# Norm rows loaded by SyncE, and other ring places for the experts' weights and the front's chunk

## What was changed

Slots 0, 1 and 2 of the experts lie at units 6 to 8, 0 to 2 and 3 to 5. The front's chunk lies in units 4 and 5 and is loaded first, ahead of all experts of its layer. PE multiplies it right behind the router's product, ahead of its wait for the choice of experts; VectorE adds its bias behind the choice, ahead of the first normed tile. The two norm rows of the second layer are issued by SP ahead of the experts, and no longer by ScalarE. Key and value pages of the attention trade their halves of the ring, and the places of the overflow block's weights, of the pairs and of `kv` move along.

```diff
+SLOT_UNIT = [6, 0, 3]
+FRONT_UNIT = 4
+PAIR_UNIT = [4, 6, 0, 2]
+OVER_UNIT = SLOT_UNIT[1]
...
         def key_page(j):
+            return ring[:, j // 2, j % 2 * D:(j % 2 + 1) * D]
+
+        def value_page(j):
             return ring[:, 4 + j // 2, j % 2 * D:(j % 2 + 1) * D]
-
-        def value_page(j):
-            return ring[:, j // 2, j % 2 * D:(j % 2 + 1) * D]
...
             def moe(l):
-                wr.at(0)
+                wr.at(FRONT_UNIT)
+                wr.take(("ada", FRONT_ADA[l]), 2, last_use(late, FRONT_ADA[l]))
+                wr.at(SLOT_UNIT[0])
                 for e in range(NE):
-                    if e == 2:
-                        wr.at(7)
-                        wr.take(("ada", FRONT_ADA[l]), 2, last_use(late, FRONT_ADA[l]))
-                        wr.at(6)
                     wr.take(("gate_up", l, e), 2, (h_full, NE * l + e + 1))
                     wr.take(("down", l, e), 1, (y_full, NE * l + e + 1))
 
             moe(0)
-            for n, unit in zip(OVER_ADA, (7, 0)):
+            for n, unit in zip(OVER_ADA, (SLOT_UNIT[2], SLOT_UNIT[0])):
...
             for half in range(2):
+                wr.take(("fox_k", half), 2, (s_full, PAGES * (DB - 1) + 4 * half + 4), loads=0)
+            for half in range(2):
                 wr.take(("fox_v", half), 2, (fo_full, GROUPS), loads=0)
-            for half in range(2):
-                wr.take(("fox_k", half), 2, (s_full, PAGES * (DB - 1) + 4 * half + 4), loads=0)
             wr.take(("fox_sc",), 1, (fo_full, GROUPS), loads=0)
-            wr.at(4)
+            wr.at(0)
             for j in range(2):
                 wr.take(("fox_wo", j), 2, last_use(lin, ("fox_wo", j, 2)))
...
             def load_experts(l):
+                load_ada(FRONT_ADA[l])
                 for e in range(3):
-                    if e == 2:
-                        load_ada(FRONT_ADA[l])
                     free_units(("gate_up", l, e))
                     load_expert(l, e, e)
                     free_units(("down", l, e))
...
             load_linear(("fox_wo", 1), W["fox_w_o"], 1)
+            wait(sp, "pt_full", 5 * DB)
+            wait(sp, "o_prompt_done", GROUPS)
+            for i, w in enumerate((W["ln_g"], W["ln_b"])):
+                sp.dma_start(ln[:, i, :], dram(w[1, 0], w[1, 0].offset, [[0, P], [1, D]]))\
+                  .then_inc(sem("gate_loaded"), 16)
             load_experts(1)
...
@@ ScalarE, ahead of the second layer's front
-            wait(act, "pt_full", 5 * DB)
-            load_norm(1, 0)
             moe_front(1)
...
@@ VectorE
             def moe_front(l):
                 dve.wait_ge(sem("router_loaded"), 16 * (2 + 3 * l))
                 choose(l)
+                add_ada(FRONT_ADA[l])
                 normed_tile(2 * l, 0)
...
                 for e in range(3):
                     rows_wanted(e, e)
-                add_ada(FRONT_ADA[l])
                 norm_rest(l)
...
@@ PE
                 route(2).then_inc(signal("router_full"), 1)
+                lin.wait_drained(pe, ("fox_wo" if l else "gla_wo", 1, 2))
+                ada(FRONT_ADA[l])
                 wait(pe, "chosen", l + 1)
...
-                lin.wait_drained(pe, ("fox_wo" if l else "gla_wo", 1, 2))
-                ada(FRONT_ADA[l])
                 wait(pe, "tab2_ready", l + 1)
```

More of the change, by code:

```diff
@@ L353, in hybrid_trunk_step @@
         sh_down = ln
-        ov_down = ring[:, 5, :].rearrange("p (f n) -> p f n", f=2)
+        ov_down = ring[:, OVER_UNIT + 2, :].rearrange("p (f n) -> p f n", f=2)
         cursor[0] = moe_end
         y_pairs = [carve(4 * D, 4, D) for _ in range(2)]
-        y_pairs += [ring[:, 2 * n:2 * n + 2, :].rearrange("p a (j n) -> p (a j) n", n=D) for n in range(4)]
+        y_pairs += [ring[:, n:n + 2, :].rearrange("p a (j n) -> p (a j) n", n=D) for n in PAIR_UNIT]
         diag = uT[:, :, :].rearrange("p c n -> p (c n)")
@@ L426, in hybrid_trunk_step @@
         moe_act = ["sigmoid_ready", "selT_ready"] + ["sh_silu", "sh_hT_ready", "sh_out"] * 3
-        moe_dve = ["chosen", "tab2_ready", "index_ready", "ada_added", "over_ready", "weighed"]
+        moe_dve = ["chosen", "ada_added", "tab2_ready", "index_ready", "over_ready", "weighed"]
         moe_dve += ["sh_hidden"] * 3 + ["diag_ready", "over_listed", "over_placed"]
@@ L540, in plan @@
             moe(0)
-            for n, unit in zip(OVER_ADA, (7, 0)):
+            for n, unit in zip(OVER_ADA, (SLOT_UNIT[2], SLOT_UNIT[0])):
                 wr.at(unit)
                 wr.take(("ada", n), 2, last_use(late, n))
-            wr.at(0)
             for n in range(2, 6):
+                wr.at(PAIR_UNIT[n - 2])
                 by_pe = (sem("pairs_half"), n // 2 + 1) if n % 2 == 0 else last_use(lin, ("comb", 0, n // 2))
                 wr.take(("pairs", n), 2, [(sem("pairs_used"), n + 1), by_pe], loads=0)
+            wr.at(4)
             for j in (2, 3):
                 wr.take(("kv", j), 2, last_use(lin, ("kv", j, 2)))
+            wr.at(0)
             for j in range(2):
                 wr.take(("kv", j), 2, last_use(lin, ("k", 4 * j + 3)))
+            wr.at(4)
             for j in range(2):
@@ L677, in load_expert @@
             def load_expert(l, e, s):
-                sp.dma_start(ring[:, 3 * s:3 * s + 2, :].rearrange("p a n -> p (a n)"),
+                at = SLOT_UNIT[s]
+                sp.dma_start(ring[:, at:at + 2, :].rearrange("p a n -> p (a n)"),
                              W["exp_w"][l, ds(e, 1)].rearrange("o p n -> p (o n)")[:, 0:2 * UNIT])\
-                  .then_inc(unit_full[3 * s], 16)
+                  .then_inc(unit_full[at], 16)
             def load_down(l, e, s):
-                sp.dma_start(ring[:, 3 * s + 2, :],
+                at = SLOT_UNIT[s] + 2
+                sp.dma_start(ring[:, at, :],
                              W["exp_w"][l, ds(e, 1)].rearrange("o p n -> p (o n)")[:, 2 * UNIT:3 * UNIT])\
-                  .then_inc(unit_full[3 * s + 2], 16)
+                  .then_inc(unit_full[at], 16)
             def load_experts(l):
+                load_ada(FRONT_ADA[l])
                 for e in range(3):
-                    if e == 2:
-                        load_ada(FRONT_ADA[l])
                     free_units(("gate_up", l, e))
@@ L1301, in load_over_weights @@
                     e = act.value_load(ov_e[0:1, ds(j, 1)], min_val=0, max_val=NE - 1)
-                    act.dma_start(ring[:, 3:6, :].rearrange("p a n -> p (a n)"),
+                    act.dma_start(ring[:, OVER_UNIT:OVER_UNIT + 3, :].rearrange("p a n -> p (a n)"),
                                   W["exp_w"][l, ds(e, 1)].rearrange("o p n -> p (o n)")).then_inc(sem(f"over_w{l}"), 16)
@@ L2442, in one @@
                     pe.wait_ge(sem("xT_ready"), e + (base + 1))
-                    pe.wait_ge(unit_full[3 * s], (i + loads[0][s]) * 16)
-                    gu = ring[:, 3 * s:3 * s + 2, :].rearrange("p a (k n) -> p k a n", n=FE)
+                    at = SLOT_UNIT[s]
+                    pe.wait_ge(unit_full[at], (i + loads[0][s]) * 16)
+                    gu = ring[:, at:at + 2, :].rearrange("p a (k n) -> p k a n", n=FE)
                     gate_up(s, gu, h_full)
@@ L2450, in one @@
                     turn_hidden(s, sem("hT_full"))
-                    pe.wait_ge(unit_full[3 * s + 2], (i + loads[1][s]) * 16)
+                    pe.wait_ge(unit_full[at + 2], (i + loads[1][s]) * 16)
                     pe.wait_ge(sem("hT_ready"), e + (base + 1))
-                    down(s, ring[:, 3 * s + 2, :].rearrange("p (f n) -> p f n", f=2), y_full)
+                    down(s, ring[:, at + 2, :].rearrange("p (f n) -> p f n", f=2), y_full)
                 wait(pe, "index_ready", l + 1)
@@ L2485, in body @@
                     pe.wait_ge(sem(f"over_w{l}"), j * 16 + 16)
-                    gate_up(1, ring[:, 3:5, :].rearrange("p a (k n) -> p k a n", n=FE), done)
+                    gate_up(1, ring[:, OVER_UNIT:OVER_UNIT + 2, :].rearrange("p a (k n) -> p k a n", n=FE), done)
                     pe.wait_ge(sem(f"over_dve{l}"), j * 3 + 2)
```

## The program it belongs to

```python
def _trunk(x, c, gla_s0, past, W):
    silu_c = jax.nn.silu(c.astype(jnp.float32)).astype(x.dtype)
    for l in range(DEPTH):                       # DEPTH = 2, N_A = 1
        mod = (silu_c @ W['ada_w'][l] + W['ada_b'][l])[:, None, :]
        sh_a, sc_a, g_a, sh_m, sc_m, g_m = jnp.split(mod, 6, axis=-1)
        u = x * (1 + sc_a) + sh_a
        if l < N_A:
            out, s_T = _gla_mixer(u, gla_s0[l], ...)
        else:
            out = _fox_mixer(u, ctx, W['fox_w_q'][l - N_A], W['fox_w_o'][l - N_A])
        x = _layer_norm(DEEPNORM_ALPHA * x + (1 + g_a) * out, W['ln_g'][l, 0], W['ln_b'][l, 0])
        u = x * (1 + sc_m) + sh_m
        y = _moe(u, W['router_w'][l], ...)       # 64 experts of 1024 -> 256 -> 1024, 8 per token, and a shared one
        x = _layer_norm(DEEPNORM_ALPHA * x + (1 + g_m) * y, W['ln_g'][l, 1], W['ln_b'][l, 1])
        if l == N_A - 1:
            k_new, v_new, logf_new = _shared_kv(x, silu_c, W['kv_w_mod'], W['kv_b_mod'], W['kv_w'], W['fox_b_f'])
            ctx = _fox_context(k_new, v_new, logf_new, past)
    return x, ...
```

## The kernel as it stood

| | us |
|---|---|
| median of 3 runs | 2025.92 (2010.43 to 2027.02) |
| span of the profiled execution | 2014.8 |
| PE busy (share of the span) | 1620.7 (80%) |
| VectorE busy | 642.3 (32%) |
| ScalarE busy | 278.5 (14%) |
| GpSimd busy | 334.3 (17%) |
| 16 DMA engines, mean over the span | 335 GB/s |

### One profiled run, no edit

The page is one execution under the profiler, slowest core; times in us unless marked ns, Lnnn a source line. Parts: engine busy times, 40 slices in busy tenths (PEclk is TensorE's granted clock), DMA queues, the critical chain, the costliest instruction groups (busy, mean ns, idle before and its releaser), DMA issues. The chain is left out here.

```text
span 2014.8 us, 32317 instructions
## 1 busy us (share of the span) xinstructions
PE 1620.7 (80%) x12497; PEld 989.2 (49%) x12498; DVE 642.3 (32%) x1736; ACT 278.5 (14%) x609; POOL 334.3 (17%) x408
## 2 busy tenths in 40 slices
PE   6997988687779987775799867776787899987765
PEld 4455654454445554443466656544444555543432
DVE  0211246411323331221621244437212233321126
ACT  0221211010011111010012122211011111110100
POOL 3000100122222222221000100000222222222220
PEclk9998999799999999998889888897899999999998
DMA  9469855799999999995844399975899999999966
GB/s 352 173 262 359 313 176 214 312 423 423 421 386 375 419 421 409 403 398 224 314 155 161 111 377 376 374 286 198 350 424 423 409 420 404 422 419 405 404 254 229
DMA packets 113445, 674.03 MB, mean 335 GB/s; under 512 B 26263, under 2 KB 38679, under 8 KB 72884
## 3 DMA queue, kind: packets, MB, share of 16 engines
q1 hardware_dynamic: 66448, 570.19, 70.3%
q10 hardware_dynamic: 21108, 55.96, 8.2%
q0 software_dynamic: 25776, 46.27, 6.4%
HBM read 651.03 MB, written 46.94 MB: 346 GB/s over the span
## 5 line engine op out<-in xcount | busy, mean ns | idle before, releaser
L2412 PE MATMUL bank<-ring,work 128*64 128x256 f32 x4128 | 487.7, 389 | 111.4 <-DMA ring<-in_exp_w 108.9
L2412 PEld LDWEIGHTS bank<-ring,work 128*64 128x64 f32 x4128 | 329.8, 140 | 305.7 <-issue 121.2
L2424 PE MATMUL bank<-ring,work 128*64 128x512 f32 x1032 | 249.9, 601 | 63.6 <-DVE work L1842 59.9
L867 POOL DMA_INDIRECT work<-u_d,work x128 | 131.8, 1029 | 787.1 <-DVE work L1810 432.1
L1810 DVE COPY work<-work 128x1 int32<-128x1 int32 (+1 forms) x128 | 19.3, 153 | 659.4 <-ACT work L1260 658.7
L2138 PE MATMUL bank<-ring,uT 128*128 128x512 f32 (+1 forms) x768 | 221.9, 506 | 5.6 <-DVE u L1560 2.7
L2138 PEld LDWEIGHTS bank<-ring,uT 128*128 128x128 f32 (+1 forms) x768 | 106.3, 170 | 115.5 <-issue 98.9
L874 POOL DMA_INDIRECT pair_d<-work x128 | 132.4, 1034 | 106.6 <-issue 68.6
L2424 PEld LDWEIGHTS bank<-ring,work 128*64 128x64 f32 x1032 | 73.6, 136 | 150.9 <-issue 146.0
L1254 ACT COPY work<-bank 128x512 f32<-128x512 f32 x128 | 75.0, 586 | 366.2 <-PE bank L2424 366.1
L2404 PE MATMUL bank<-ident,work 128*128 128x128 f32 x516 | 97.5, 312 | 32.3 <-DMA work<-u_d,work 32.3
(11 more groups left out here) (366 smaller groups left out, 1554.4 us busy)
## 6 DMA issues: line engine op xcount, KB each, us to landing
ring<-in_exp_w SPq DMA_DIRECT2D x128, 2048.0 KB, 21.3
ring<-in_exp_w SPq DMA_DIRECT2D x128, 1024.0 KB, 20.9
ring<-in_ada_w SPq DMA_DIRECT2D x24, 2048.0 KB, 13.4
ring<-in_cache_k SPq DMA_DIRECT2D x64, 512.0 KB, 12.8
ring<-in_cache_v SPq DMA_DIRECT2D x64, 512.0 KB, 13.9
ring<-in_gla_w_in SPq DMA_DIRECT2D x6, 2048.0 KB, 17.4
ring<-in_kv_w_mod SPq DMA_DIRECT2D x4, 2048.0 KB, 10.8
work<-pair_d ACTq DMA_DIRECT2D x4, 2048.0 KB, 10.3
```

Source lines behind the costliest of these rows:

```text
L867: pool.indirect_dma_start(out=xg[:, s, :], out_offset=None, in_=u_d, in_offset=bass.IndirectOffsetOnAxis(ap=xi[:, s:s + 1], axis=0), bound ...
L2412: ins = mm(psum[s][64 * c:64 * c + 64, 0:2 * P].rearrange("p (a n) -> p a n", a=2), xT[:, s, j * P + 64 * half:j * P + 64 * half + 64], gu ...
L2424: ins = mm(psum[3 + s][64 * c:64 * c + 64, :], hT[:, s, 64 * f:64 * f + 64], w[:, f, c * 512:(c + 1) * 512], start=(f == 0), stop=(f == 1) ...
```

## Measured

Change in run time: -1.0%.

The changed kernel took 1998.97 us (median of 4 runs, 1996.94 to 2002.65), the kernel before in the same comparison 2023.10 us (4 runs, 2010.43 to 2027.02): ratio 0.990, 95% interval 0.9861 to 0.9939. A second comparison of the two, with six runs of the changed kernel and eleven of the kernel before, gave 0.9918 (0.9890 to 0.9947). The profiled execution of the changed kernel has a span of 1999.4 us against 2014.8.

A forecast was written before the change was run, and what follows sets the result against it. The prediction took each layer to be bound by its weight stream from the first expert on, so only an earlier start counts; 2.7 us from the norm rows plus 2 x 2.5 from the gathers gave 2018 us, range 2002 to 2027.

The forecast's parts named there:

- The stream of weights is the bound: Each layer from its first expert on: DMA 98% busy for 530 us, PE 441, in the second layer; earlier slot-2 load saves no bytes.
- The norm rows would land in about 5 us: Second layer's front: issued first, their 1 MB lands in about 5 us, not 12.68; folding begins some 7 us earlier.
- The path gets back the 2.74 us of PE's wait: Second layer's output products: PE waits only 2.74 us for the residual, so only that comes back.
- A quiet gather: Gather of expert 0's rows, 7.33 us beside the third expert's and shared weights' loads; without them 2 to 3 us less per layer.
- The moved chunk costs nothing: Choice of experts: PE idles then, and VectorE's 1.37 us wait behind the first normed tile exceeds the added bias.
- The early loads of the first layer: First layer's front: 5 MB, 12 us of DMA, might delay the mixer samples' state loads as much; then about 2031 us.
- The sum: Whole kernel: 2.7 + 2 x 2.5, about 8 us of 2025.9, so 2018 us, 0.4% faster.

## Review

### Why the prediction was right in its main mechanism and too small in its sum

The main cause of the gain is that the third expert's load, and the shared weights queued behind it, left the time of the gathers. With the front's chunk multiplied while VectorE chooses the experts, these 5 MB are issued some 21 us ahead of the gather and are over by then. The gather of expert 0's rows fell from 7.5 to 3.5 us in each layer, 8.0 us in all, and everything behind it, the stream included, starts that much earlier. Held back to the gather's time with nothing else altered, the same loads made both gathers 7.0 us long again. The second cause is the norm rows: loaded first they give 4.8 us from the output products to the router's scores (44.90 to 40.12 us), and alone 0.9977 of the time. With 1.1 us from the second layer's first expert and 0.3 us lost at the first layer's, the stages that the change touches give 13.6 us of 2014.8 (ratio 0.993), against 0.990 and 0.992 measured, with 0.993 inside both intervals. Added up in the same way, these stages agree with the three kernels that have a part of the change: 5.0 us with the norm rows alone moved (0.9975, measured 0.9977), 1.9 us with the new places alone (0.9991, measured 0.9986) and 8.1 us with the third expert held back (0.9960, measured 0.9968). The medians of the two comparisons fell by more, 24.1 and 19.2 us; that the rest comes from the change isn't shown.

Point by point:

- *The stream of weights is the bound, and an earlier load of the third expert saves none of its bytes; only the start counts.* Right. The last stage, from the first load into a freed slot to the end, took 589.64 us before and 588.84 after, at 98% DMA share and 404 GB/s in both.
- *The norm rows would land in about 5 us, and folding would begin some 7 us earlier.* Right: VectorE waited 5.08 us for them instead of 11.95.
- *The path gets back the 2.74 us of PE's wait and no more.* This step was wrong. The wait went, but the stage gave 4.8 us. The products of both sides of the wait took 15.70 and 15.80 us at a granted clock of 0.89 and 0.90; without the break the same products took 29.62 us at 0.94, which is 1.9 us less. The prediction took their length as given. The windows show where the time was: in the kernel before, the products on both sides, and then the first of those behind the wait, at the lower of the clock's two levels, 1.2 GHz (0.50):

```profile
1340.97:1356.67 15.70, 15.70 (x32) 6.59 (x32) 5.20 (x5) 0.00 (x0) 0.00 (x0) 0.89 0.54 222
...
1359.41:1375.21 15.80, 15.80 (x81) 8.18 (x81) 13.30 (x19) 0.59 (x2) 0.00 (x0) 0.90 0.17 53
...
1359.41:1362.68 3.27, 3.27 (x4) 1.51 (x5) 3.11 (x5) 0.00 (x0) 0.00 (x0) 0.50 0.00 0
```

  Both kernels have a first such stretch of some 3 us near the start of these products, behind a wait of 2.0 and 2.2 us for the second half of `fox_wo`; the second stretch is in the kernel before alone. In the changed kernel the clock is full (2.4 GHz) over the last 25.74 us of the same products:

```profile
1340.14:1365.88 25.74, 25.74 (x109) 12.56 (x107) 20.67 (x26) 0.59 (x2) 0.00 (x0) 1.00 0.55 209
```

  The prediction also doesn't say what the norm rows on SP do for the new places: with the places changed and the rows left on ScalarE, they landed after 16.88 us instead of 12.68, PE waited 10.90 us, and most of the quick gathers' gain was lost (ratio 0.9986). The norm rows on SP are what makes the new places pay.
- *A quiet gather saves an estimated 2 to 3 us in each layer.* The mechanism was right, the size too small: 4.0 us in each. The estimate named no row of a gather on quiet DMA engines to go by.
- *The moved chunk costs nothing, as PE idles while the experts are chosen.* Right: PE waited 6.99 us for the choice before and 4.22 us with the chunk's 2.84 us of products ahead of it; from the router's scores to the gather 23.27 us before and 23.28 after, and VectorE still waited 0.81 us for PE behind its first normed tile.
- *The early loads of the first layer might hold up the state loads of the samples.* They couldn't: the last state load is issued at 239.6 us and no state load takes over 25.6 us to land, so all are there before the chunk's load is issued at 269.19. What the early loads met were the stores of the samples' states, which took up to 16.2 us to land instead of 3.9. The DMA share rose from 0.49 to 0.83 in the 36 us behind the second load of `gla_wo`, as the windows of the kernel before and of the changed kernel show:

```profile
264.00:300.00 36.00, 30.55 (x131) 20.21 (x129) 19.21 (x41) 7.37 (x17) 0.00 (x0) 0.92 0.49 167
```

```profile
269.00:304.60 35.60, 30.15 (x129) 19.93 (x128) 19.21 (x41) 7.19 (x17) 0.00 (x0) 0.92 0.83 316
```

The way from the first load of `gla_wo` to the first gather took 120.39 us before and 119.86 after, so the slower stores cost the path nothing.

- *The sum: 2.7 us and twice 2.5, about 8 us, so 2018 us, in a range of 2002 to 2027 us.* Too small: the touched stages, those of the first paragraph, gave 13.6 us, 4.8 at the output products, 8.0 at the gathers and 0.8 at the first experts. The forecast started from a median of 2025.92 us; the measured ratio of 0.990 makes that 2005.7 us, inside the range, while the 1998.97 us beside a median of 2023.10 lie 3 us below its low end.

What stays open is the rest of the span's difference. From the end of the first layer's experts to the first load of `w_q` the two traces of the kernel before took 123.71 and 125.77 us and five others 116.2 to 118.4. One of these five, with only the norm rows moved, has the same instructions up to there as the kernel before, so the change isn't needed for it; whether the change, which moves the ring places of the pairs and of `kv` there, makes the slower course rarer, two traces against five can't tell. Between the traces of the kernel before and of the changed one it is worth 5.3 to 7.8 us.

That the rows land early on SP and late on ScalarE fits what the Trainium skill states in "DMA: Bandwidth & Descriptors", section "Queues, rings and completion order": on each DMA engine one queue's descriptors are consumed in order, and between queues the engine takes turns, packet by packet. The runs agree for SP's own queue: with 5 MB issued right behind them the rows' wait was 5.08 us. On ScalarE's queue the rows were under way beside the weights for 12.68 us with 3 MB and 16.88 us with 5 MB, which fits turns as well; how large a share a turn gives, no run here was made to show.

### What to carry to other kernels

When a stage is bound by a stream, look for what its first consumer waits for, and for large loads that are issued just as a small transfer on that path is under way: moving them into an idle stretch here shortened a 256 KB gather from 7.5 to 3.5 us. Loads that move forward collide with whatever is small and urgent there, so decide for each such row what must be issued ahead of it. And compare stage by stage between cuts that all kernels share, with a second trace of the same kernel at hand: spans alone mixed a gain of 13.6 us with differences of 5 us and more in stretches that the change wasn't meant to alter.

### What the runs showed of the hardware that was not expected

- The same instructions differ between executions by as much as the effects here: the combine and key/value stage took 123.71, 125.77 and 116.20 us in three traces with identical instructions up to its end, and its last 16 combine products took 8.17, 8.64 and 4.45 us at a granted clock of 0.54, 0.51 and 1.00. In the changed kernel's first trace PE was at 0.66 in the window of 20 to 40 us, before anything that was changed, against 0.90 in its second trace and 0.88 in the kernel before; in that first trace the first load of `gla_wo` came 6.2 us later than in the second.
- A break of 2.74 us in a row of matmuls cost 4.6 us: 34.24 us with it (15.70, 2.74 and 15.80) and 29.62 us without. For the first 3.27 us behind the break the granted clock was 0.50.
